# Prompt attention heads of a decoder layer: values stationary by head pairs, mask added in PSUM, probabilities divided on GpSimd

## What was changed

The mask is added in place in PSUM, on the two triangular blocks alone (256 columns), and maxima and exponentials read PSUM, with three score banks in turn. VectorE inverts each head's sums as soon as they are there, and GpSimd multiplies the probabilities by them before they are turned. Values are now the stationary operand: two heads lie in the two column halves of TensorE, and their result stands by feature, so that `turn_heads` and its evictions go. The conv state is turned in four parts among the heads, and the first cache page is turned after head 13.

```diff
 # VectorE
 def mask_max(hd):
-    s = hd % 2
+    b = HEAD_BANK[hd % 3]                       # (0, 7, 1)
     dve.wait_ge(sc_ps, hd + 1)
-    if hd >= 2:
-        dve.wait_ge(exp_done, hd - 1)
-    v.tensor_tensor(sS[:, s, :], PS[:, s, 0:384], const[:, C_MASK:C_MASK + 384], ALU.add
-                    ).then_inc(masked, 1)
+    if hd >= 4:
+        dve.wait_ge(exp_done, hd - 3)
+    z = PS[:, b, :].rearrange("p (a n) -> p a n", n=P)[:, 0:3:2, :]
+    v.tensor_tensor(z, z, tri, ALU.add).then_inc(masked, 1)
     dve.wait_ge(masked, hd + 1)
-    v.tensor_reduce(nm[:, s, 0:1], sS[:, s, 0:128], AX_X, ALU.max, negate=True)
-    v.tensor_reduce(nm[:, s, 1:2], sS[:, s, 128:384], AX_X, ALU.max, negate=True).then_inc(nmax, 1)
+    v.tensor_reduce(nm[:, hd % 4, 0:1], PS[:, b, 0:128], AX_X, ALU.max, negate=True)
+    v.tensor_reduce(nm[:, hd % 4, 1:2], PS[:, b, 128:384], AX_X, ALU.max, negate=True).then_inc(nmax, 1)
...
 def heads_out(g):
...
-    dve.wait_ge(exp_done, 4 * g + 4)
-    own.done(v.reciprocal(rl[:, :, hs], ls[:, :, hs]))
-    own.wait()
-    dve.wait_ge(pv_ps, 4 * g + 4)
-    v.tensor_tensor(otok[:, :, hs, :], PS[:, 4 + g % 2, :].rearrange("p (t h d) -> p t h d", t=2, h=4),
-                    rl[:, :, hs].unsqueeze(3).to_broadcast([P, 2, 4, VH]), ALU.mult).then_inc(o_sb, 1)
+    dve.wait_ge(pv_ps, 2 * g + 2)
+    v.tensor_copy(oTr[:, 2 * g:2 * g + 2, :].rearrange("p j n -> p (j n)"),
+                  PS[:, VALUE_BANK[g % 2], :]).then_inc(o_sb, 1)
...
+def invert_sum(hd):
+    dve.wait_ge(exp_done, hd + 1)
+    v.reciprocal(rl[:, :, hd], ls[:, :, hd]).then_inc(rl_done, 1)
 
 mask_max(0)
 for hd in range(H):
     if hd + 1 < H:
         mask_max(hd + 1)
+    if hd >= 1:
+        invert_sum(hd - 1)
...
 # GpSimd
-pool.wait_ge(pv_ps, H)
+for hd in range(H):
+    pool.wait_ge(rl_done, hd + 1)
+    for t, (c0, c1) in enumerate(((0, 128), (128, 384))):
+        z = pS[:, hd % 4, c0:c1]
+        i_ = nc.gpsimd.tensor_tensor(z, z, rl[:, t, hd:hd + 1].to_broadcast([P, c1 - c0]), ALU.mult)
+    i_.then_inc(p_scaled, 1)
+pool.wait_ge(pv_ps, PAIRS)
 nc.gpsimd.memset(Pr[:, :, :, :], 0.0)
...
 # TensorE
 def scores(hd):
-    b = hd % 2
+    b = HEAD_BANK[hd % 3]
...
-    if hd >= 2:
-        pe.wait_ge(masked, hd - 1)
+    if hd >= 3:
+        pe.wait_ge(exp_done, hd - 2)
...
 def turn_probs(hd):
     b = 2 + hd % 2
-    pe.wait_ge(exp_done, hd + 1)
+    pe.wait_ge(p_scaled, hd + 1)
...
-def values(hd):
...
-    mm(PS[:, b, c], pTs[:, hd % 2, 0:128], vtok[:, 0, vc], start=True, stop=True)
-    c = slice(SEQ + VH * hq, SEQ + VH * hq + VH)
-    mm(PS[:, b, c], pTs[:, hd % 2, 128:256], vtok[:, 0, vc], start=True, stop=False)
-    mm(PS[:, b, c], pTs[:, hd % 2, 256:384], vtok[:, 1, vc], start=False, stop=True).then_inc(pv_ps, 1)
+def values(j):
...
+    for m in range(2):
+        hd = 2 * j + m
+        mm(PS[VH * m:VH * m + VH, b, SEQ * q:SEQ * q + SEQ], vtok[:, 0, VH * hd:VH * hd + VH],
+           pTs[:, hd % 4, 0:256], start=True, stop=False)
+    for m in range(2):
+        hd = 2 * j + m
+        i_ = mm(PS[VH * m:VH * m + VH, b, SEQ * q + 128:SEQ * q + SEQ], vtok[:, 1, VH * hd:VH * hd + VH],
+                pTs[:, hd % 4, 256:384], start=False, stop=True)
+    i_.then_inc(pv_ps, 1)
...
-scores(0)
-scores(1)
+for hd in range(3):
+    scores(hd)
 for hd in range(H):
-    if hd + 2 < H:
-        scores(hd + 2)
     if hd == 0:
         mod_rows(ADA_FFN)
         pe.wait_ge(zst_done, 2)
+    if hd + 3 < H:
+        scores(hd + 3)
     turn_probs(hd)
-    if hd >= 1:
-        values(hd - 1)
-    if hd == 14:
-        turn_state(0)
-    if hd == 15:
-        pe.wait_ge(masked, H)
-        turn(0, 0, 0, 0, 0, True)
-values(H - 1)
-turn_state(1)
-pe.wait_ge(o_sb, 3)
-pe.wait_ge(pT_sb, H)
+    if hd >= 2 and hd % 2 == 0:
+        values(hd // 2 - 1)
+    if hd + 1 in STATE_HEADS:                   # (6, 8, 10, 12)
+        turn_state(STATE_HEADS.index(hd + 1))
+    if hd == PAGE_HEAD:                         # 13
+        pe.wait_ge(st_sb, 4)
+        turn(0, 0, 0, 0, 0, True, 6)
+values(PAIRS - 1)
+pe.wait_ge(o_sb, 3)
 sequence(0, 0, 0, first=True)
...
 gate_pair(0)
...
-turn_heads(0, 4)
-turn_heads(1, 5)
 gate_pair(1)
...
 gate_pair(2)
-pe.wait_ge(g_free, G_GATE + 3)
-turn_heads(2, 2)
-turn_heads(3, 3)
```

More of the change, by code:

```diff
@@ L88 @@
 GATE_BANKS = (2, 6, 4, 6, 4, 6, 4, 6)
+STATE_HEADS = (6, 8, 10, 12)
+PAGE_HEAD = 13
 OUT_KTS = [(0, 4), (4, 8), (8, 12), (12, 16), (16, 19), (19, 22)]
@@ L229, in decoder_layer @@
         qr4 = sb("qr4", [P, H // 4, 4, ROPE], at=o + 13184)
-        otok = sb("otok", [P, 2, H, VH], at=o)
+        oTr = sb("oTr", [P, KT, SEQ], at=o)
         mrg = sb("mrg", [P, KT, T], at=o + 8448)
@@ L248, in decoder_layer @@
         qtok = sb("qtok", [P, NT, H, QK], at=o)
-        sS = sb("sS", [P, 2, 384], at=o + 8192)
-        pS = sb("pS", [P, 2, 384], at=o + 11264)
+        pS = sb("pS", [P, 4, 384], at=o + 4096)
         qtokS = qtok[:, 2, 0:H // 4, :]
-        pTs = sb("pTs", [P, 2, 384], at=o + 14336)
+        pTs = sb("pTs", [P, 4, 384], at=o + 10240)
         zst = sb("zst", [CW - 1 + NB, D], at=X + 14208)
@@ L260, in decoder_layer @@
         sqb = sb("sqb", [P, 2, D], at=o + 8448)
-        oT = sb("oT", [P, KT, T], at=o + 8448)
         qabs = sb("qabs", [P, NB, 2, H], at=o + 17408)
@@ L284, in decoder_layer @@
         gqkb = sb("gqkb", [P, QK], at=o); o += 384
-        nm = sb("nm", [P, 2, 2], at=o); o += 32
+        nm = sb("nm", [P, 4, 2], at=o); o += 32
         o += 64
@@ L301, in decoder_layer @@
         SCORES = [(0, 0), (2, 320)]
+        HEAD_BANK = (0, 7, 1)
+        VALUE_BANK = (4, 5)
+        PAIRS = H // 2
         PS = ctx.enter_context(nc.psum_tensor("PS", [P, 8, 512], F32))
@@ L359, in decoder_layer @@
                   "sub_done", "p_done", "lsum_done"])
-        ot_ps, ot_sb = sem("ot_ps"), sem("ot_sb")
+        ot_ps = sem("ot_ps")
+        rl_done, p_scaled = sem("rl_done"), sem("p_scaled")
         prn_done, kr_sq = sem("prn_done"), sem("kr_sq")
@@ L568, in _ @@
             first_pages(1, range(4))
-            sp.wait_ge(st_ps, 2)
+            sp.wait_ge(st_ps, 4)
             sp.dma_start(wuvF[:, :, :], uv).then_inc(in_wuv, 16)
@@ L989, in _, with state_columns, page_hi @@
                 i_.then_inc(zst_done, 1)
[L992 to L997, removed]
+            def state_columns(k):
+                i, n = k // 2, k % 2
+                act.wait_ge(st_ps, k + 1)
+                f(stbuf[:, 4 * n:4 * n + 4, 4 * i:4 * i + 4, :].rearrange("p f b t -> p f (b t)"),
+                  PS[:, 6, 0:480].rearrange("p (f c) -> p f c", f=4), ACT.Copy).then_inc(st_sb, 1)
             def turned(hd):
                 act.wait_ge(pT_ps, hd + 1)
-                if hd >= 2:
-                    act.wait_ge(pv_ps, hd - 1)
-                f(pTs[:, hd % 2, :], PS[:, 2 + hd % 2, 0:384], ACT.Copy).then_inc(pT_sb, 1)
-            for hd in range(H):
-                s = hd % 2
-                act.wait_ge(nmax, hd + 1)
-                if hd >= 2:
[L1009 to L1012, removed]
-                if hd >= 1:
-                    turned(hd - 1)
-                if hd == 15:
-                    state_columns(0)
-            turned(H - 1)
-            def page_hi(pg, n):
+                if hd >= 4:
+                    act.wait_ge(pv_ps, (hd - 4) // 2 + 1)
+                f(pTs[:, hd % 4, :], PS[:, 2 + hd % 2, 0:384], ACT.Copy).then_inc(pT_sb, 1)
+            def page_hi(pg, n, bank=0):
                 act.wait_ge(kT_ps, pg + 1)
@@ L1024, in page_hi @@
                 if n % 4 == 0:
-                    f(krT[:, (n // 4) % 2, :], PS[:, 0, KL:KL + P], ACT.Copy)
-                f(kTH[:, n % 2, :], PS[:, 0, 0:KL], ACT.Copy).then_inc(kTH_done, 1)
+                    f(krT[:, (n // 4) % 2, :], PS[:, bank, KL:KL + P], ACT.Copy)
+                f(kTH[:, n % 2, :], PS[:, bank, 0:KL], ACT.Copy).then_inc(kTH_done, 1)
+            for hd in range(H):
+                s, b = hd % 4, HEAD_BANK[hd % 3]
+                act.wait_ge(nmax, hd + 1)
+                if hd >= 4:
+                    act.wait_ge(pT_ps, hd - 3)
+                f(pS[:, s, 0:128], PS[:, b, 0:128], ACT.Exp, bias=nm[:, hd % 4, 0:1], accum_out=ls[:, 0, hd:hd + 1])
+                f(pS[:, s, 128:384], PS[:, b, 128:384], ACT.Exp, bias=nm[:, hd % 4, 1:2],
+                  accum_out=ls[:, 1, hd:hd + 1]).then_inc(exp_done, 1)
+                if hd >= 2:
+                    turned(hd - 2)
+                if hd in STATE_HEADS:
+                    state_columns(STATE_HEADS.index(hd))
+                if hd == PAGE_HEAD + 1:
+                    page_hi(0, 0, 6)
+            turned(H - 2)
+            turned(H - 1)
             def page_sq(pg, n, s, b):
@@ L1066, in _ @@
             act.wait_ge(memz, 6)
-            page_hi(0, 0)
-            state_columns(1)
             sequence(0, 0, first=True)
@@ L1080, in gate_columns @@
                 f(sig[:, 2 * i:2 * i + 2, :], PS[:, GATE_BANKS[i]:GATE_BANKS[i] + 2, 0:T], ACT.Sigmoid).then_inc(g_free, 1)
```

(99 more changed lines are left out.)

## The computation

```python
def one_block(args):
    qb, qp = args
    s = jnp.einsum('bqhd,bkhd->bhqk', qb, k).astype(jnp.float32) * scale
    s = jnp.where(k_pos[None, :] <= qp[:, None], s, -jnp.inf)
    p = jax.nn.softmax(s, axis=-1)
    return jnp.einsum('bhqk,bkhd->bqhd', p, v)
...
a_out = jnp.einsum('bthd,hdo->bto', o, wts['w_attn_out'])
```

## Baseline

| what | before |
|---|---|
| time, median of 3 runs (lowest to highest) | 1144.75 us (1144.63 to 1146.4) |
| span of the profiled execution | 1143.5 us |
| TensorE matmul busy / weight load busy | 98% / 95% |
| VectorE / ScalarE / GpSimd busy | 68% / 51% / 6% |
| TensorE's granted clock, all slices | 0.9 or more of full speed |
| first scores of the prompt's heads start | 359.99 us |
| first turning of probabilities starts | 364.35 us |
| last turning of probabilities starts | 388.05 us |
| last values matmul of the heads starts | 390.21 us |
| first key product of the first page starts | 393.31 us |
| 8 of the 16 matmuls of `turn_heads` | 1.03 us, beginning to end |

### One profiled run, no edit

How to read it: one execution, slowest core, us unless ns; L and a number is a source line. 1 busy time by engine, 2 the same in 40 slices (tenths; PEclk the granted TensorE clock), 3 DMA queues, 4 the chain that set the end, 5 groups by cost and what they waited for, 6 DMA issues and landing times.

```text
span 1143.5 us, 25908 instructions
## 1 busy us (share of the span) xinstructions
PE 1122.7 (98%) x9549; PEld 1086.8 (95%) x9549; DVE 778.4 (68%) x1325; ACT 581.7 (51%) x1153; POOL 67.8 (6%) x136
## 2 busy tenths in 40 slices
PE   5999999999999999999999999999999999999998
PEld 3899999999898899999999999999999999999998
DVE  4655553567777688888888888888757666555543
ACT  3444453346576655455545454554566545444432
POOL 2000000010000100101010110101020010000000
PEclk9999999999999999999999999999999999999999
DMA  9987578947344440021211202032257684555552
GB/s 324 314 292 269 183 254 289 348 167 222 99 142 127 133 133 2 20 65 33 52 47 36 62 22 73 13 84 71 57 150 254 227 272 131 183 183 177 177 184 71
DMA packets 165629, 169.84 MB, mean 149 GB/s; under 512 B 25780, under 2 KB 144071, under 8 KB 165525
## 3 DMA queue, kind: packets, MB, share of 16 engines
q1 hardware_dynamic: 163799, 166.83, 45.6%
q10 hardware_dynamic: 1742, 1.88, 0.5%
HBM read 167.13 MB, written 2.49 MB: 148 GB/s over the span
## 4 chain that ended last, share of the span: by engine, by line
PE 92%; DVE 2%; SPq 2%; ACT 1%; DMA 1%; issue 1%; POOL 0%; DVEq 0%; ACTq 0%
PE PS L1894 27%; PE PS L1895 27%; PE PS L1896 27%; PE PS L1971 2%; SPq L451 2%; PE PS L2367 1%; PE PS L2342 1%; PE PS L2343 1%; DMA raw<-in_w_ffn_in 1%; PE PS L2288 1%; PE PS L2099 1%; PE PS L2308 0%; PE PS L2338 0%; DVE wL L1172 0%; PE PS L2287 0%
## 5 line engine op out<-in xcount | busy, mean ns | idle before, releaser
L1172 DVE TENSOR_TENSOR wL<-raw,wH 128x1024 fp32r<-128x1024 f32 (+2 forms) x208 | 246.3, 1191 | 209.8 <-ACT wH L717 208.4
L717 ACT ACTIVATE wH<-raw 128x1024 fp32r<-128x1024 f32 (+2 forms) x208 | 213.2, 1029 | 245.6 <-PE PS L1896 224.7
L1894 PE MATMUL PS<-uH,wH 128*128 128x264 f32 x1024 | 294.2, 287 | 4.5 <-DVE uL L1233 4.0
L1895 PE MATMUL PS<-uL,wH 128*128 128x264 f32 x1024 | 291.8, 285 | 0.0
L1896 PE MATMUL PS<-uH,wL 128*128 128x264 f32 x1024 | 291.4, 285 | 0.0
L1894 PE MATMUL PS<-wqH,kTH 128*128 128x336 f32 (+2 forms) x768 | 255.7, 333 | 0.0
L1896 PE MATMUL PS<-wqH,kTL 128*128 128x336 f32 (+2 forms) x768 | 246.1, 320 | 0.0
L1895 PE MATMUL PS<-wqL,kTH 128*128 128x336 f32 (+2 forms) x768 | 245.9, 320 | 0.0
L1894 PEld LDWEIGHTS PS<-uH,wH 128*128 128x128 f32 x1024 | 193.9, 189 | 7.9 <-issue 6.4
L1895 PEld LDWEIGHTS PS<-uL,wH 128*128 128x128 f32 x1024 | 194.2, 190 | 0.0
L1896 PEld LDWEIGHTS PS<-uH,wL 128*128 128x128 f32 x1024 | 193.6, 189 | 0.0
(11 more groups left out here) (343 smaller groups left out, 1497.8 us busy)
## 6 DMA issues: line engine op xcount, KB each, us to landing
raw<-in_w_ffn_in SPq DMA_DIRECT2D x86, 512.0 KB, 3.5
adaw<-in_w_ada SPq DMA_DIRECT2D x72, 512.0 KB, 6.5
raw<-in_w_ffn_out SPq DMA_DIRECT2D x32, 512.0 KB, 3.5
raw<-in_w_in SPq DMA_DIRECT2D x32, 512.0 KB, 4.5
kv<-in_cache_kv_latent SPq DMA_DIRECT2D x128, 128.0 KB, 2.0
raw<-in_w_ffn_out SPq DMA_DIRECT2D x16, 384.0 KB, 3.0
raw<-in_w_attn_out SPq DMA_DIRECT2D x8, 512.0 KB, 4.1
raw<-in_w_conv_out SPq DMA_DIRECT2D x8, 512.0 KB, 4.7
```

Source lines behind the costliest of these rows:

```text
L717: f(wH[:, k, 0:width], raw[:, k, 0:width], ACT.Copy).then_inc(w_hi, 1)
L1172: v.tensor_tensor(wL[:, k, 0:width], raw[:, k, 0:width], wH[:, k, 0:width].bitcast(F32), ALU.subtract).then_inc(w_lo, 1)
L1894: mm(dst, a[0], b[0], start=start, stop=False)
L1895: mm(dst, a[0], b[1], start=False, stop=False)
```

## Timing with the edit

The edit cost 0.58% of the run time.

The changed kernel takes 1151.37 us (median of 4 runs, 1150.58 to 1153.73) where before takes 1144.7 us (median of 4 runs); the ratio is 1.0058, with a 95% interval of 1.0045 to 1.007. It is slower by 6.7 us, and 1149 us (1141 to 1155) was forecast. The profiled execution is the slowest of the four: 1153.73 us, with a span of 1151.6 us where before's span is 1143.5 us.

A forecast was written before the change was run, and what follows sets the result against it. A ring of waits was to bound the heads: first turning +1 us, heads +9, end of stage -3.5, `turn_heads` -2.2, net about +4.5 us. Forecast 1149 us, 8 times in 10 between 1141 and 1155.

The forecast's parts named there:

- The ring as forecast: In the heads, TensorE, VectorE and GpSimd wait in a circle: 4.4 us for two heads, where before took 3.3.
- The strongest way to a gain: In the heads, division and hand-overs stay below TensorE's own 1.36 us a head; kernel 1135 us; chance of faster 0.17.
- The saving in values: In the heads, column halves side by side: about 0.65 us a pair, 0.32 a head, saving 16 x 0.30 = 4.8 us.
- The end of the stage: Between heads and pages, a shorter gap and state and page turned inside the waits give back about 3.5 us.
- the turnings that left the gate's products: Among the gate's products, `turn_heads` goes, which saves about 2.2 us.
- The sum: Over the whole kernel, losses and savings together make it about 4.5 us slower, net.
- the first turning 0.41 us later: At the start of the heads, the first turning was claimed to come about 1 us later.
- lost in the heads: From first to last turning, 7 x 4.4 + 2 = 33 us instead of 23.7, so +9.
- the step from head 14 to head 15: At the end of the heads, the 2 us added to seven rounds of 4.4 us up to the last turning.

The follow-up runs named there:

- a kernel with the same heads whose clock stayed up: The changed kernel with only ScalarE's eviction of each part of the conv state one head later; 1150.21 us, ratio 1.0039.
- the short division: The changed kernel with GpSimd multiplying only 8 columns of each of a head's two blocks, order and waits unchanged; 1148.08 us, ratio 1.0016.

## Afterwards

### Why the prediction was right, and where its sum was off

**The main cause.** The change made the kernel slower because the orders of TensorE, VectorE and GpSimd close to a ring. A head's probabilities are turned only after GpSimd's division; that waits for VectorE's reciprocal, which stands in VectorE's order behind the mask of the head two places on; that mask waits for scores that TensorE issues only behind the turning of two heads before. One round serves two heads and takes 4.51 us, where TensorE alone needed 3.3 us before. From the first turning to the last it is 31.81 us instead of 23.70, so 8.1 us are lost. The run that shows it moved one reciprocal ahead of one mask, with no work taken away: two heads at the start fell to 3.02 us, and the kernel from a ratio of 1.0058 (1.0045 to 1.007) to 1.0017 (1.0007 to 1.0027). With one more order mended, that of ScalarE's conv-state evictions, the same work ran at 0.9982.

**The ring as forecast.** The round was put together as turning 0.33, values 0.65, scores to mask 0.91, mask and maxima 1.05, reciprocal and hand-overs 0.35, division 1.15, 4.4 us in all. The trace has, from start to start, turning to values 0.48, values to scores 0.80, scores to mask 0.96, mask to reciprocal 1.01, then 0.23 and 1.03 for the division: 4.51 us. The division was sized too long (two products of 0.97 us together), the values and their issue too short. The strongest way to a gain, that GpSimd and the hand-overs are quick enough to leave TensorE its own pace of 1.36 us a head, did not come true: even in a kernel that divides 8 columns of each block, 0.36 us a head, two heads took 3.90 us.

**The saving in values.** Two column halves of TensorE were expected to run side by side, 0.65 us for two heads. The changed trace has 0.80 us: 0.48 for the four 256-column passes (377.75 to 378.23) and 0.32 for the four 128-column ones with the gap behind them. The 0.48 are about as much as one head's 256-column scores with half the passes (378.88 to 379.31, 0.43 us). So they do run side by side, and this was worth 0.44 us for two heads against 2 x 0.62 us before; the ring ate it. The Trainium skill says in "TensorE: Matmul & The Clock Gate", Part 3 (Packing small matmuls), that matmuls at different tile positions run concurrently in the array; the trace agrees, with the 0.48 us.

**The end of the stage and `turn_heads`.** 3.5 us were expected back between the heads and the pages; 1.84 came in the profiled execution of the change, and 2.92 in a kernel with the same heads whose clock stayed up (2.34 us from the last turning to the first page's product, where before took 5.26). 2.2 us were expected from the turnings that left the gate's products (before, eight of the sixteen took 1.03 us); with the same turnings put back, their results unused, the kernel took 1153.6 us, a ratio of 1.0076 (1.0059 to 1.0093), about 2.1 us more than without, though the two intervals overlap.

**What failed in the sum.** The sum came to +4.5 us net; 6.7 were measured. Its own terms, as the runs measured them at full clock, come to less than it: the first turning 0.41 us later (1 forecast), 8.1 us lost in the heads (9), 2.92 given back at the end of the stage (3.5) and about 2.1 by the turnings (2.2), +3.5 us together. The sum held every stage at full speed and had no term for TensorE's clock. In the profiled execution, the slowest of the four, the granted clock stood at half (1.2 GHz) just behind the heads, so that the step to the first page took 3.42 us instead of 2.34 and that page's products 4.79 instead of 3.06; and it stood there again for about 4 us among the gate's products, an estimated 1.7 us. That is 4.5 of the 8.1 us by which this execution's span is longer than before's. So 1149 us lies within 2.4 us of the measured time partly by luck: terms that were sized too long (2 us for the step from head 14 to head 15, which took 1.28, and 1 us for the later first turning, which took 0.41) stood where the clock's term was missing.

What the clock takes differs from one execution to the next. The four executions of the changed kernel took 1153.73, 1151.93, 1150.81 and 1150.58 us at mean clocks of 0.992, 0.994, 0.996 and 0.995; and with the short division one execution at 0.999 took 1144.37 us, where the median of ten is 1148.08. With the heads' pace untouched, and ScalarE's state evictions one head later, the kernel lost 0.39% (0.25 to 0.53), about 4.5 us, and its profile has no fall behind the heads, though one among the gate's products.

What makes the clock fall was not settled. Filling TensorE's waits with dead matmuls kept it up behind the heads, but four kernels without filling kept it up there as well. The Trainium skill describes in "TensorE: Matmul & The Clock Gate", "HAM oscillation — how this bites in real kernels", a kernel whose TensorE waits for a DMA between bursts of matmuls and goes back to the lower clock at each of these waits. The traces here do not show that a wait is the cause: around the same wait of 2.2 us ahead of head 14 the clock fell in two kernels (to 0.50 from 398 to 402 us in the change, to 0.50 from 388 to 390 us with both orders mended) and stayed at 1.00 in three others, and the fall among the gate's products came while TensorE was busy throughout (4.00 of 4 us from 834 to 838 and from 838 to 842 us in the change).

**What the prediction did not see.** A second ring: the four parts of the conv state, turned on TensorE among the heads, are evicted at once in ScalarE's order, ahead of exponentials that the next heads need. With the first ring opened it held two heads at 4.31 us from head 6 on, as long as parts of the state came; evicting the parts one head later made it 3.39. Mended alone, that order left first to last turning at the 31.81 us of the change.

### What to carry to other kernels

When work moves to an engine that stood idle, write down each engine's order and follow one item round: a wait that stands behind a later item's work in some engine's order closes a ring, and the sum of its latencies, divided by the items it spans, sets the pace, however little each engine is busy. Rows in which every engine shows idle time and each names the next as releaser are the mark of such a ring; moving one instruction in one order is the cheapest test. Open one ring and look for the next before you judge the change: here two moves of order, with no work removed, turned 0.58% slower into 0.18% faster.

### What was not expected of the hardware

The clock of TensorE fell to half for some 3 to 7 us inside a kernel whose TensorE was 98% busy over the span. Of the profiles of the changed kernel and its six variants two show a fall at the end of the heads or just behind them, and five show one among the gate's products; the profile of before shows neither. An exponential of 128x128 with its source in PSUM took 371 ns, where the same one from SBUF took 401 ns before; the mask added in place in PSUM took 431 ns for 256 columns, where 384 columns into SBUF took 555 ns. In the profile GpSimd's product of 256 columns took 612 ns and of 128 columns 399 ns, 1.66 ns a column beside a fixed part of about 0.19 us, which agrees with 201 ns for 8 columns.
